# Issue place of the identity products in the second block's output projection

## The diff under test

The identity products, with the wait for VectorE's part of the convolution ahead of them, are issued after block 2 of the projection instead of after block 4, in both layers. Blocks 3 and 4 (both of branch c) follow them. No instruction is added or removed, on this engine or another.

```diff
-                for j in range(5):
+                for j in range(3):
                     wout([j])
                 pe.wait_ge(S("conv_a"), l + 1)
                 for t in range(NT):
                     for f in range(3):
                         mm = pe.matmul(psum[:, 4 + t, f * P:(f + 1) * P], cacc[:, f, tt(t)], ident, start=False,
                                        stop=(f == 2))
                         release(mm) if f < 2 else mm.then_inc(S("ca_done"), 1)
+                for j in (3, 4):
+                    wout([j])
                 pe.wait_ge(S("a_act"), l + 1)
                 pe_transpose(pe, f"cata_{l}", [[cat[:, t, c * P:(c + 1) * P] for c in (0, 1) for t in range(NT)],
                                                [cat[:, t, 2 * P:3 * P] for t in range(NT)]])
```

## The program it belongs to

```python
for l in range(2):
    h = rms_norm_2(x, ffn1_norm[l])
    x = x + 0.5 * swiglu_ffn(h, ffn1_w_gate[l], ffn1_w_up[l], ffn1_w_down[l])
    h = rms_norm_2(x, mix_norm[l])
    p = h @ w_in[l]
    a_val, a_gate, b_u, b_v, c_b, c_c, c_x = jnp.split(p, SPLITS, axis=-1)
    a = a_val * jax.nn.sigmoid(a_gate)                             # 384 channels
    a = causal_depthwise_conv(a, conv_a_w[l]) + conv_a_b[l]        # 31 taps
    a = jax.nn.silu(layer_norm_2(a, ln_a_g[l], ln_a_b[l]))
    b = chunked_spatial_gating(jax.nn.gelu(b_u), jax.nn.gelu(b_v),
                               ln_v_g[l], ln_v_b[l], w_s[l], b_s[l])
    c = c_b * causal_depthwise_conv(c_c * c_x, conv_c_w[l])
    x = x + jnp.concatenate([a, b, c], axis=-1) @ w_out[l]         # 1024 x 1024
    h = rms_norm_2(x, ffn2_norm[l])
    x = x + 0.5 * swiglu_ffn(h, ffn2_w_gate[l], ffn2_w_up[l], ffn2_w_down[l])
```

## Where the time went without the edit

| | us |
|---|---|
| time, median of 3 (lowest, highest) | 3462.75 (3461.13, 3463.34) |
| the profiled execution: time, span | 3468.29, 3466.5 |
| PE busy | 3101.5 (89%) |
| DVE busy | 2088.7 (60%) |
| ACT busy | 1306.3 (38%) |
| mean granted TensorE clock | 0.932 |
| line 1340, the projection's products, both layers | 128 instructions, median 592 ns |
| line 1354, the identity products, both layers | 24 instructions, median 275 ns |

### Its profile

The page is one execution under the profiler, slowest core; times in us unless marked ns, Lnnn a source line. Parts: engine busy times, 40 slices in busy tenths (PEclk is TensorE's granted clock), DMA queues, the critical chain, the costliest instruction groups (busy, mean ns, idle before and its releaser), DMA issues. The chain is left out here.

```text
span 3466.5 us, 53141 instructions
## 1 busy us (share of the span) xinstructions
PE 3101.5 (89%) x19008; PEld 2742.7 (79%) x19008; DVE 2088.7 (60%) x3673; ACT 1306.3 (38%) x1837; POOL 20.8 (1%) x41
## 2 busy tenths in 40 slices
PE   8969799897999899999898989798854899999999
PEld 8967576897998698998597867785553799999998
DVE  5544543556557555557556544774389866666666
ACT  4423423343343243343243432332225744444443
POOL 0000000000000000000000000000000000000000
PEclk9989699998999999999999958898987999999999
DMA  7565143555553554554455504313420155555554
GB/s 245 185 157 187 42 154 122 168 182 182 187 186 123 182 186 161 193 185 137 146 184 172 188 17 143 122 49 123 138 92 0 61 185 189 184 188 187 187 187 158
DMA packets 141255, 525.50 MB, mean 152 GB/s; under 512 B 16154, under 2 KB 16154, under 8 KB 138320
## 3 DMA queue, kind: packets, MB, share of 16 engines
q1 hardware_dynamic: 134768, 490.79, 43.1%
q0 software_dynamic: 5520, 30.97, 2.8%
q10 hardware_dynamic: 848, 2.10, 0.2%
HBM read 520.65 MB, written 3.15 MB: 151 GB/s over the span
## 5 line engine op out<-in xcount | busy, mean ns | idle before, releaser
L485 PEld LDWEIGHTS psum<-xpair,wpair 128*128 128x128 f32 x11712 | 1465.7, 195 | 53.2 <-DVE wpair L456 30.4
L485 PE MATMUL psum<-xpair,wpair 128*128 128x256 f32 x11712 | 1478.6, 286 | 29.7 <-DVE wpair L456 27.4
L456 DVE TENSOR_TENSOR wpair<-ring,wpair 128x1024 fp32r<-128x1024 f32 (+1 forms) x872 | 1061.3, 1220 | 667.2 <-ACT wpair L453 664.8
L453 ACT CAST wpair<-ring 128x1024 fp32r<-128x1024 f32 (+1 forms) x872 | 909.3, 1044 | 1057.1 <-PE psum L485 925.6
L485 PE MATMUL psum<-wpair,hpair 128*128 128x512 f32 x3120 | 755.4, 391 | 0.3 <-DVE wpair L456 0.3
L485 PEld LDWEIGHTS psum<-wpair,hpair 128*128 128x128 f32 x3120 | 570.0, 189 | 108.0 <-DVE wpair L456 0.5
L485 PE MATMUL psum<-wpair,xpair 128*128 128x512 f32 (+3 forms) x1536 | 355.4, 393 | 23.9 <-DVE wpair L456 21.5
L485 PEld LDWEIGHTS psum<-wpair,xpair 128*128 128x128 f32 x1536 | 292.5, 196 | 84.5 <-DVE wpair L456 17.5
L756 ACT ACTIVATE small<-psum 128x256 f32<-128x256 f32 x260 | 99.8, 384 | 461.6 <-PE psum L485 461.6
L607 PE MATMUL psum<-kc,arena 128*128 128x128 f32 (+1 forms) x340 | 75.8, 395 | 218.6 <-DVEq L848 79.1
L607 PEld LDWEIGHTS psum<-kc,arena 128*128 128x128 f32 (+1 forms) x340 | 59.6, 203 | 236.1 <-DVEq L848 83.3
(11 more groups left out here) (299 smaller groups left out, 1610.7 us busy)
## 6 DMA issues: line engine op xcount, KB each, us to landing
ring<-wstream SPq DMA_DIRECT2D x934, 512.0 KB, 3.4
arena<-rows POOLq DMA_DIRECT2D x18, 1024.0 KB, 5.1
arena<-diag POOLq DMA_DIRECT2D x2, 1728.0 KB, 11.0
tbuf<-arena POOLq DMA_DIRECT2D x1, 2048.0 KB, 45.0
arena<-tbuf POOLq DMA_DIRECT2D x2, 1024.0 KB, 10.0
arena<-x_feat ACTq DMA_DIRECT2D x4, 256.0 KB, 8.8
res<-x_tok ACTq DMA_DIRECT2D x1, 1024.0 KB, 10.9
arena<-mem_feat POOLq DMA_DIRECT2D x1, 1024.0 KB, 5.0
```

The lines of the kernel that those rows point to most:

```text
L453: eng.copy(hi, raw).then_inc(S("w_hi"), 1)
L456: eng.tensor_tensor(wpair[:, 1, o % PAIRS, 0:w], raw, hi.bitcast(F32), ALU.subtract)\
L485: mm = pe.matmul(out_, a[i], b[j], start=start and n == 0, stop=stop_ and last)
```

## Measured

The edit hardly moved the run time (-0.35%).

| | before | changed |
|---|---|---|
| median of 8 runs, us | 3461.75 | 3449.16 |
| lowest, highest | 3456.62, 3463.34 | 3441.08, 3454.26 |
| the profiled execution: time, span | 3468.29, 3466.5 | 3449.25, 3447.5 |

The ratio is 0.9965, with a 95% interval of 0.9955 to 0.9976: of 3461.75 us that is 12.1 us less, 8.3 to 15.6. The forecast was 15.

A forecast was written before the change was run, and what follows sets the result against it. TensorE was taken to set the mixer's pace except in its wait for branch a. Per layer 5.36 us of wait and 2.1 of clock make 7.5, 15 for two: 3462.75 - 15 = 3447.7 us, range 3445.0 to 3453.5.

The forecast's parts named there:

- The input is ready in time: Mixer projection: VectorE's taps end 1.9 us before block 2 does, so the identity products moved behind it should not wait.
- The whole wait goes: Mixer, TensorE's wait for branch a: blocks 3 and 4 fill it, TensorE ends last by 1.5 us, saving 5.36 us.
- The clock comes back: Blocks 5 to 7 and the six transposes behind the wait: full clock returns, 1.5 + 0.6 = 2.1 us a layer.
- Nothing behind it takes the gain back: Residual, norm and feed-forward just move earlier; a little may be lost to ring slots 3 and 4 released 1.5 us later.
- The sum: Both layers: 7.5 us a layer, 15 us for the two, giving 3447.7 us.

## Looking back

### Why the prediction was right

The main cause is TensorE's wait for branch a (the 31-tap convolution with its layer norm and SiLU), 5.5 of the 7.4 to 7.5 us by which each of the two layers got shorter. Before, TensorE issued the identity products (which add VectorE's part of the convolution, and so start the chain to branch a) behind five blocks of the projection, and then had nothing to do for 5.36 us while VectorE and ScalarE ran the layer norm and the SiLU. The change puts two projection blocks, about 6.9 us of work that is due anyway, into that time. The other 1.9 us a layer are clock: after the wait TensorE had run at a granted clock of 0.5 to 0.6, and now it runs at 1.00. Two runs show it. With the changed order kept but the wait for branch a placed ahead of those two blocks, the 5.36 us came back and the kernel took 3462.88 us against 3463.24 for the kernel before, the same within its interval; the early start alone is worth nothing. With the old order kept and the wait filled by useless products, the transposes still began 6.86 us after the identity products, exactly as before, but the clock stayed at 1.00; from the first block of the projection to the next norm's transposes a layer then took 44.5 us, between the 46.3 to 46.4 of before and the 38.9 of the changed kernel.

Point by point:

- **The input is ready in time.** Forecast: VectorE's part of the convolution ends about 1.9 us before the third block (block 2) of the projection does, so the moved products don't wait. The trace shows 1.95 us and no wait. With the products one block earlier TensorE did wait, 1.43 us, and a layer lost 1.7 us.
- **The whole wait goes.** Forecast: 5.36 us a layer, with TensorE done 1.5 us after branch a. Measured: 5.5 us up to the transposes of branch a, TensorE last by 1.4 us. The 0.16 us on top are an overlap that the forecast left out: the identity products take 1.50 us to their end, but block 3 starts 1.34 us after their start. The margin is what makes the place right: with one block fewer behind the identity products, 1.92 us of wait were left.
- **The clock comes back.** Forecast: 2.1 us a layer, taken from products that ran at half speed behind the wait. It set the low clock against a full one later without a row for it; the trace of the kernel before shows 1.00 at the latest 3.2 us after block 5 started. Measured with the filled wait: 1.9 and 1.8 us; in the changed kernel 0.6 + 1.3 = 1.9 us. The term was real and sized about 10% too high: the forecast gave the 24 products of blocks 5 to 7 10.3 us at full clock, and they take 10.54, mostly because the last one's own length (592 ns) is more than the spacing of 430 ns. The Trainium skill ("TensorE: Matmul & The Clock Gate", Part 1) says that a gate lets through half or all of the array's clock depending on how busy the array has lately been. By that rule, useless work serves as well as useful work, and the trace agrees: with the filler the clock stayed at 1.00, where it had fallen to 0.5 to 0.6 at the start of blocks 5 to 7.
- **Nothing behind it takes the gain back.** The later release of two ring slots and their clash with the load of the parameter row were named as a possible small loss. The DMA share at block 5 rose from 0.44 to 0.82, but no product waited for a slot, and blocks 5 to 7 took 10.54 us, their time at full clock. Between the two stretches the profiled execution took 0.5 us more than before and behind them 0.8 us more. What these 1.3 us are is not shown; behind the second stretch the profiled executions of all kernels differ by up to 6.4 us (1769.9 to 1776.3).
- **The sum.** From the first block of the projection to the next norm's transposes the two layers took 7.5 and 7.4 us less, 14.9 in all, against a forecast of 15. That the sum fits so closely is in part luck, as the wait came out 0.16 us a layer larger and the clock about 0.2 us smaller than forecast. The medians differ by 12.6 us, and the ratio gives 12.1 with an interval of 8.3 to 15.6, which holds 14.9. The forecast of 3447.7 us was 1.5 us below the measured 3449.16; this is closer than the gain came (12.6 against 15), because the median of the kernel before is 1.0 us lower over eight runs than the 3462.75 over three from which the forecast was counted.

One expectation that I held after the prediction failed: that a wait of 1.9 us would leave the clock alone. With the identity products one block later the clock was 1.00 during the wait and 0.99 in the transposes, and then fell to 0.50 at block 5; 1.7 us of clock were lost, nearly the 1.9 that the long wait had cost, and a layer took 42.7 us instead of 40.8.

### What to carry to other kernels

When an in-order engine feeds a chain on other engines and later waits for its result, look for the earliest point at which its own input is ready, and put independent work of at least the chain's length behind the feeding instruction rather than ahead of it; moving the feed without filling the wait is worth nothing. Compute both margins from the timeline (input ready before the feed, filler ends after the chain), since one place too early cost 1.7 us a layer here and one too late 3.7 to 3.8. A TensorE wait can cost more than its length: here one of 5.36 us cost 1.9 us more in clock behind it, one of 1.92 us cost 1.6 to 1.7 us more, and one of 1.43 us cost nothing in clock.

### What the hardware showed that I had not expected

The length of one wait did not tell what it cost in clock. A wait of 1.43 us, in the kernel with the identity products one block earlier, was followed by a granted clock of 1.00. A wait of 1.92 us, in the kernel with them one block later, followed by 0.87 us of transposes and a gap of 0.61, was followed by a clock of half speed, and cost 1.7 and 1.6 us in the two layers (12.22 and 12.13 against 10.54 for the same 24 products), hardly less than the wait of 5.36 us did. Both kernels were profiled once and each shows its pattern in both layers, but what in the sequence decides is not settled by these runs.

A single profiled execution could also mislead by more than a third of the gain. Block 0 of the first layer started at 1123.77 us in the kernel before, at 1118.35 in the changed one, and at 1113.92 and 1123.88 in two of the others, though the first moved instruction comes only after that point. So 5.4 of the 19.0 us between the spans of before and after were there ahead of the change. The trace places it: the two kernels are level at 361.3 us (361.26 before, 361.33 changed), and a group of products behind it starts at 493.15 us before and at 487.86 changed. From 300 to 500 us the mean granted clock was 0.80 in the two executions that reached block 0 late (1123.77 and 1123.88), 0.85 in the three that reached it at 1117.80 to 1118.52, and 0.87 in the one at 1113.92. So the clock of that earlier stretch goes with the scatter; why it differed where the instructions are the same is not shown. The times from block 0 to the next norm's transposes agreed within 0.2 us between the two layers of every kernel, and they are what the verdicts above rest on.
